# Five gathered heads instead of three ahead of the dense sweep, and one spread tile per row instead of two

### What is the reference?

```python
def peer_ffn(xn, w_q, sub_keys, u_tab, v_tab):          # 8 heads, 128 keys per half, top 16
    q = (xt @ w_q).reshape(T, PEER_HEADS, 2, PEER_HALF)
    scores = jnp.einsum('thpd,hpnd->thpn', q, sub_keys)
    s_top, i_top = lax.top_k(scores, PEER_TOPK)
    cand = s_top[:, :, 0, :, None] + s_top[:, :, 1, None, :]
    cand_idx = i_top[:, :, 0, :, None] * PEER_NKEYS + i_top[:, :, 1, None, :]
    f_s, f_i = lax.top_k(cand.reshape(T, PEER_HEADS, 256), PEER_TOPK)
    experts = jnp.take_along_axis(cand_idx.reshape(T, PEER_HEADS, 256), f_i, axis=-1)
    gates = jax.nn.softmax(f_s, axis=-1)
    ...
    uc = u_tab[ec]                                      # u_tab, v_tab: 16384 experts x 1024
    hid = jax.nn.gelu(jnp.einsum('td,ted->te', xc, uc), approximate=False)
    vc = v_tab[ec]
    return jnp.einsum('te,ted->td', gc * hid, vc)
```

### Which lines change?

`XH` becomes 5: the v rows of heads 0 to 4 are summed on TensorE, ahead of the sweep, and `SWEEP_FROM` goes from row slot 64 to 96. The 64 spread tiles are made one per row slot over heads 2 to 5, where two per slot were made over heads 2 and 3. On all three engines that take part:

```diff
-XH = 3
+XH = 5
 SWEEP_FROM = (XH + 1) * TOPK
...
-                    if 2 <= g < 4:
-                        g_copy(2 * (TOPK * (g - 2) + s))
-                        g_copy(2 * (TOPK * (g - 2) + s) + 1)
+                    if 2 <= g < 6:
+                        g_copy(TOPK * (g - 2) + s)
                     if g <= XH:
                         diag(g - 1, s)
...
-                    if 2 <= g < 4:
-                        spread_i(2 * (TOPK * (g - 2) + s))
-                        spread_i(2 * (TOPK * (g - 2) + s) + 1)
+                    if 2 <= g < 6:
+                        spread_i(TOPK * (g - 2) + s)
                     for n in pairs_at(TOPK * g + s):
                         pair(n)
...
-                    if 2 <= g < 4:
-                        g_tile(2 * (TOPK * (g - 2) + s))
-                        g_tile(2 * (TOPK * (g - 2) + s) + 1)
+                    if 2 <= g < 6:
+                        g_tile(TOPK * (g - 2) + s)
                     v_sum(g - 1, s)
```

### What did one profiled run look like?

One profiled execution on the slowest core, in us unless ns is written; L12 is line 12 of the kernel. 1 busy time (PEld: TensorE's weight loads), 2 busy tenths in 40 slices (PEclk: granted clock), 3 DMA queues, 4 the chain that ended last, 5 costly groups with the idle time before them and its releaser, 6 DMA issues.

```text
span 1934.8 us, 20173 instructions
## 1 busy us (share of the span) xinstructions
PE 1702.2 (88%) x7114; PEld 1150.5 (59%) x7114; DVE 1199.9 (62%) x2712; ACT 323.0 (17%) x571; POOL 721.4 (37%) x656
## 2 busy tenths in 40 slices
PE   7999799988995786676879999899899898999998
PEld 3454578677574564454646666556566565565664
DVE  4633443543439998888656676766676666766555
ACT  3213223221111112343300010010110000100001
POOL 0001644642013143343335445445445444454442
PEclk9999799999998898898989999899999999999999
DMA  8000000005134345586679999999899999999996
GB/s 315 1 1 1 1 1 1 1 1 207 44 141 155 107 144 173 189 307 209 218 277 389 364 361 403 350 363 391 333 387 360 354 386 339 367 380 353 391 356 242
DMA packets 117412, 452.74 MB, mean 234 GB/s; under 512 B 11456, under 2 KB 16832, under 8 KB 108608
## 3 DMA queue, kind: packets, MB, share of 16 engines
q0 software_dynamic: 73856, 268.48, 38.2%
q1 hardware_dynamic: 43456, 182.98, 24.2%
HBM read 440.92 MB, written 10.49 MB: 233 GB/s over the span
## 4 chain that ended last, share of the span: by engine, by line
PE 38%; DMA 23%; DVE 16%; issue 10%; POOL 7%; ACT 3%; DVEq 1%; POOLq 0%; SPq 0%
DMA R<-in_peer_u,SMALL 22%; POOL R L1115 5%; PE PS L758 4%; PE PS L1641 4%; PE PS L1600 3%; PE PS L1666 3%; PE PS L1653 3%; DVE H L1463 3%; PE PS L905 3%; PE PS L1573 2%; PE PS L913 2%; DVE R L1434 2%; PE PS L917 2%; ACT R1A L1122 2%; PE PS L1633 2%
## 5 line engine op out<-in xcount | busy, mean ns | idle before, releaser
L1115 POOL DMA_INDIRECT R<-in_peer_v,SMALL x256 | 294.3, 1150 | 657.8 <-DVE H L1463 422.0
L1666 PE MATMUL PS<-R,R1B 128*128 128x512 f32 x1024 | 468.7, 612 | 52.4 <-DVE R1B L1478 52.2
L1653 PE MATMUL PS<-MIXT,R 128*128 128x256 f32 x2048 | 455.4, 381 | 12.8 <-DMA R<-in_u_keys 12.8
L1653 PEld LDWEIGHTS PS<-MIXT,R 128*128 128x128 f32 x2048 | 391.2, 191 | 93.7 <-issue 29.7
L1666 PEld LDWEIGHTS PS<-R,R1B 128*128 128x128 f32 x1024 | 200.1, 197 | 286.5 <-issue 283.0
L1109 POOL DMA_INDIRECT R<-in_peer_u,SMALL x256 | 283.4, 1107 | 225.2 <-DVE SMALL L1434 85.4
L1434 DVE CUSTOM_DVE_ANT_0 R<-R,MIXT 128x1024 f32<-128x1024 f32 x128 | 156.8, 1225 | 202.0 <-DMA R<-in_peer_u,SMALL 201.9
L1463 DVE SCALAR_TENSOR_TENSOR H<-R,SMALL,H 128x1024 f32<-128x1024 f32 x208 | 266.8, 1283 | 21.2 <-DMA R<-in_peer_v,SMALL 17.8
L1434 DVE CUSTOM_DVE_ANT_0 R<-R,R1B 128x1024 f32<-128x1024 f32 x128 | 155.8, 1224 | 93.4 <-DMA R<-in_peer_u,SMALL 91.2
L1641 PE MATMUL PS<-R,MIXT 128*128 128x512 f32 x192 | 102.1, 657 | 82.3 <-ACT MIXT L1122 82.3
L1122 ACT ACTIVATE MIXT<-PS 128x512 f32<-128x512 f32 (+1 forms) x66 | 39.7, 606 | 405.9 <-PE PS L1653 339.3
(11 more groups left out here) (268 smaller groups left out, 2015.2 us busy)
## 6 DMA issues: line engine op xcount, KB each, us to landing
R<-in_u_keys SPq DMA_DIRECT2D x64, 1024.0 KB, 8.1
R<-in_peer_v SPq DMA_DIRECT2D x64, 1024.0 KB, 9.0
R1A<-in_peer_wq SPq DMA_DIRECT2D x2, 4096.0 KB, 17.7
g_spill<-R1A SPq DMA_DIRECT2D x2, 4096.0 KB, 15.0
CONST<-g_spill SPq DMA_DIRECT2D x16, 512.0 KB, 11.8
R1A<-in_w_in SPq DMA_DIRECT2D x4, 1152.0 KB, 10.3
R1A<-in_w_out SPq DMA_DIRECT2D x2, 2048.0 KB, 10.1
R<-in_peer_u,SMALL POOLq DMA_INDIRECT x256, 8.3
```

Of the source, the lines that this page charges most:

```text
L1115: pool.indirect_dma_start(VR[s % VN], None, peer_v[0], bass.IndirectOffsetOnAxis(ap=EXPERT[(g - 1) % 3][:, s:s + 1], axis=0)) \
L1653: ins = mm(PS[:, 4 + n % 4, 2 * P * i:2 * P * (i + 1)], u[:, i, k, :], N2TD[:, k, :], start=k == 0, stop=k == KD - 1)
L1666: ins = mm(PS[:, 2 * c + half, :], w[:, i, c, :], vd[:, i, 512 * half:512 * half + 512], start=False, stop=n == PAIRS - 1 and i == 1)
```

### How long did it take before?

| | before |
|---|---|
| time, median of 3 runs | 1930.91 us (1922.49 to 1936.61) |
| time of the profiled execution | 1936.61 us |
| span of the profiled execution | 1934.8 us |
| TensorE busy | 1702.2 us (88%) |
| VectorE busy | 1199.9 us (62%) |
| ScalarE busy | 323.0 us (17%) |
| GpSimd busy | 721.4 us (37%) |
| row products `v_sum` (L1641), first and last start | 636.9 and 951.9 us |
| spread tiles `g_tile` (L1633), first and last start | 760.5 and 949.0 us |
| DMA share and rate, 850 to 900 us | 0.69, 256 GB/s |
| DMA share and rate, 1100 to 1200 us | 0.98, 382 GB/s |
| idle of TensorE before L1666, up to VectorE's L1478 | 52.2 us |

### What was predicted before the run?

Two successive stages count in full: the row loop through TensorE and ScalarE, and the sweep of TensorE products with waits. 1931 + 124 for the loop - 65 from the sweep = 1990 us, range 1945 to 2035 us.

### Faster or slower?

New time over old: 1.0262, so slower.

| | before | after |
|---|---|---|
| time, median | 1931.77 us (4 runs) | 1981.19 us (4 runs, 1979.24 to 1983.41) |
| ratio after / before | | 1.0262, 95% interval 1.0222 to 1.0303 |
| span of the profiled execution | 1934.8 us | 1986.2 us |
| rows ahead of the sweep: first spread tile to first product of the sweep | 760.5 to 952.3, 191.8 us | 762.5 to 1080.0, 317.5 us |
| sweep: first product with u to start of the last product with v | 952.3 to 1926.3, 974.0 us | 1080.0 to 1977.7, 897.7 us |

The kernel became 49 us slower. In the spans the difference is 51.4 us: 2.0 us up to the first spread tile, 125.7 us more in the first stage, 76.3 us less in the second, and nothing after the last product.

A forecast was written before the change was run, and what follows sets the result against it.

The forecast's parts named there:

- The stage ahead of the sweep was to grow by 124 us: Gathered rows looping through TensorE and ScalarE before the sweep: longer rows stage plus two more heads' selections, about 124 us.
- the row of 5.07 us: Loop ahead of the sweep: dropping one of two spread tiles gives about 4.1 us, so 64 rows take 262 us, not 162.
- two more selections: Ahead of the sweep: each head's top-k selection holds TensorE about 12 us, so two more heads add 24 us.
- The sweep was to give 65 of about 75 us: Sweep of 64 pairs: 176 row slots beside it, not 208, return 65 of about 75 us of waits and lower clock.
- a pair of TensorE's products as 13.6 us: Sweep: a pair needs 13.6 us of TensorE (1399.83 to 1413.39), or 874 us for 64.
- its start: Start of the sweep: some 26 us beyond TensorE's products, which stays after the change.
- the cause of the sweep's waits: Sweep: waits mostly on VectorE's product L1478, held by gathered rows at a DMA share of 0.92 to 0.98.
- The forecast's strongest way to a faster kernel, 1866 us: DMA-bound sweep returns 90 us; VectorE-paced loop ahead adds 25 us; chance of faster by over 1% was 0.07.
- 4.6 us for VectorE: Loop ahead of the sweep: VectorE's two spreads and a dot take 4.6 us a row, so VectorE is not the limit.

### Why was the prediction right, and what in it was off?

The prediction held in its direction and its range: 1990 us were forecast, 1981.2 measured.

**The stage ahead of the sweep was to grow by 124 us; it grew by 125.7.** The forecast took the row of 5.07 us, struck out one spread tile of 0.98 and kept the 1.3 us in which TensorE waits for ScalarE, which gave 4.1 us a row; 4.17 were measured. The rows alone account for 64 x 4.17 less 32 x 5.07, 105 us, where 100 were forecast. The remainder, which the forecast gave to two more selections, is 21 us where 24 were forecast. The two small misses partly cancel.

**The main cause of the 49 us is this stage: 32 gathered rows were moved from beside the sweep, where TensorE has work to hide them, to a place ahead of it where they are exposed, and they were moved into a loop that holds each of the 64 rows 1.3 us for ScalarE's copy.** Two measurements split it. With ScalarE making the diagonal ahead of the copy, the changed kernel took 1934.7 us and its stage 268.9 us in place of 317.5. With the same order in the kernel before, that one took 1911.9 us and its stage 171.7 us in place of 191.8. So without the wait the move still cost 22.8 us: the stage grew by 97.2 us and the sweep gave back 73.7. The other 28.5 us of the 125.7 are the wait, paid in 64 rows and not in 32. A third kernel agrees (one run): with the tiles left two to a row and only the number of heads raised to five, the stage was 97.8 us longer than before and 27.9 us shorter than in the changed kernel, the added 32 rows took 98 us at a DMA share of 0.92, and the kernel took 1953.6 us.

**The sweep was to give 65 of about 75 us; it gave 76.3.** This term was too small by 11 us, and it is the term of the sum that was mis-sized. The forecast held that 10 us of the waits and the lower clock would stay, and gave no reason. None stayed: in its steady part the sweep takes 860 us where it took 934, with TensorE busy throughout and a granted clock of 1.00 (2.4 GHz) where it was 0.97. Three kernels with 176 rows beside the sweep and quite different stages ahead of it (the changed one, the one with the diagonal ahead, the one with two tiles a row) took 897.7, 896.3 and 896.3 us for it, which marks TensorE's own limit. The 75 us themselves came out near the truth by luck, as two terms beside them were off against each other. The forecast read a pair of TensorE's products as 13.6 us from a line that holds only 31 of the pair's 32 instructions with u, as the window cut off the first; and 64 times 13.6 are 870 us, not the 874 it gave. The next pair's start and the start of the one behind it, both uncut:

```profile
1413.39 7.07 PE L1653 MATMUL PS<-MIXT,R 128*128 128x256 f32 x32
...
1427.16 5.13 PE L1653 MATMUL PS<-MIXT,R 128*128 128x256 f32 x23
```

That is 13.77 us, or 881 us for 64, and the sweep at its limit took 897.7. So its start costs 17 us over the products, not 26; 10 us of them are a wait for the first loads of u. The 9 us by which the forecast lay too high are these 11 us, less 2 us of stage.

**The step that was too narrow is the cause of the sweep's waits.** The forecast put them on VectorE's product, held by gathered rows under a high DMA share. The wait was there (52.2 us before, none after), but the share of DMA is not the whole of it: it hardly fell, from 0.94 to 0.92. Fetching the v rows beside the sweep at half width shortened the sweep by 48.6 us; leaving every transfer whole and halving VectorE's accumulation shortened it by 30.3 us. So both parts of a row's chain, its transfer and VectorE's work on it, keep VectorE from getting ahead of TensorE. What then shows as the wait is mostly the top-k selection, which VectorE makes once a head in 9 us: 46.2 of the 52.2 us ended within 5 us of one. Nine selections lay beside the sweep after the change too (11 before) and held nothing, as VectorE was ahead there (it waited 206.1 us for TensorE, before 20.0). The forecast counted the selections ahead of the sweep and not those beside it; their share is read from the trace, as no run took one away. The Trainium skill, "DMA: Bandwidth & Descriptors", section "Issuing engines are not separate DMA queues", says that DMAs started by SyncE and GpSimd run on the same 16 DMA engines and interleave. That is in line with the first of the two runs, but doesn't explain the second.

**The forecast's strongest way to a faster kernel, 1866 us, had a stage paced by VectorE at 3 us a row and a sweep that gives 90 us.** By its own figures 64 rows at 3 us are 30 us more than the 162 of before, where it added 25. Its pace exists (with the diagonal ahead, unstalled rows came 2.61 us apart) but not in this order of ScalarE's work, and not for all rows, since gathers then hold some. The sweep gave 73.7 to 77.7 us in the kernels with 176 rows beside it, each at TensorE's limit, so 90 were not to be had. The forecast's 4.6 us for VectorE in a row with two tiles was also too high: with the diagonal ahead such a row took 4.40 us.

**How many heads to move has a diminishing return.** With four heads in place of three, and the tiles spread over 16 more rows, the stage cost 60.5 us more and the sweep gave 58.0, and the kernel took 1940.2 us (ratio 1.0032, 1.0005 to 1.0060). The fifth head cost 65.2 us and gave 18.3.

### What carries over to other kernels?

Work moved from beside a long stage to ahead of it has to be priced twice: at the pace of the place it goes to (here 3.04 to 3.06 us a row with the wait out of the loop, 4.17 in the loop as written), and by what the long stage can still give before its own engine is full (here 76 us in all, 58 of them for the first 16 rows). Read the pace from one period of the timeline and keep every wait in it that the change does not remove; spreading work thinner over more rounds multiplies a wait that is paid once per round. Where an engine does two things per round, and one of them is waited for, look at their order on that engine first: swapping two operations on ScalarE was worth 1.0% on the kernel before, about 19 us, and 46 us on the changed one. And where a long stage waits once per period, look at what else the engine it waits for does at that moment: here that was the selection, which held nothing once VectorE was ahead.

### What did the runs show of the hardware that was not expected?

Halving the width of the v rows beside the sweep took more bytes away than time of the DMA engines. The steady sweep of that kernel (columns as in the windows above):

```profile
990.00:1875.00 885.00, 864.64 (x2963) 565.35 (x2961) 600.40 (x1067) 73.52 (x123) 434.20 (x381) 0.99 0.89 321
```

The window moved 284 MB where the kernel before moved 337 in its 934 us, 16% less, while the engines' busy time (share times length) fell from 878 to 788 us, 10%. Per busy time they moved 361 / 0.94 = 384 GB/s before and 321 / 0.89 = 361 here. The half-width rows alone don't explain this. The queue of SyncE, whose loads are the same in both, moved 135.8 MB in 37.3% of 934 us before and 135.3 MB in 41.5% of 885 us here, so its rate per busy time fell by about the same 6% (390 to 368 GB/s) as that of the gathers' queue (380 to 357). What slows both stays open.

Halving the columns of VectorE's accumulation took it from 1283 to 749 ns, not to half.
